# Sums of squares ahead of the last tile's turning, and spare products ahead of the first

**Trace summary.** How to read it: one execution, slowest core, us unless ns; L and a number is a source line. 1 busy time by engine, 2 the same in 40 slices (tenths; PEclk the granted TensorE clock), 3 DMA queues, 4 the chain that set the end, 5 groups by cost and what they waited for, 6 DMA issues and landing times. The chain is left out here.

```text
span 3035.0 us, 28837 instructions
## 1 busy us (share of the span) xinstructions
PE 2395.5 (79%) x10620; PEld 1205.1 (40%) x10620; DVE 1378.3 (45%) x3209; ACT 544.3 (18%) x1381; POOL 755.6 (25%) x628
## 2 busy tenths in 40 slices
PE   8999897877877787789999988787767676655556
PEld 5755443333333333256877554444323233111111
DVE  4252310000000000065433766667876777777775
ACT  3132100000000000032121312222222222222221
POOL 0000000000000000012401433333444444545553
PEclk9989999999999999989999999998878888777777
DMA  4104899999999999741335999999999999999998
GB/s 151 35 14 169 335 426 426 426 427 426 427 426 426 426 426 426 300 160 56 110 127 194 413 426 425 426 426 424 404 425 426 426 426 427 423 426 419 416 423 343
DMA packets 141403, 1051.89 MB, mean 347 GB/s; under 512 B 22272, under 2 KB 25424, under 8 KB 50768
## 3 DMA queue, kind: packets, MB, share of 16 engines
q0 software_dynamic: 82944, 545.32, 43.0%
q1 hardware_dynamic: 58320, 504.73, 40.4%
HBM read 1054.16 MB, written 20.97 MB: 354 GB/s over the span
## 5 line engine op out<-in xcount | busy, mean ns | idle before, releaser
L2377 PE MATMUL psum<-peer_ring,peer_block 128*64 128x512 f32 x2040 | 624.9, 745 | 381.6 <-DVE peer_block L2710 381.4
L2221 POOL DMA_INDIRECT peer_ring<-in_peer_uv,peer_pick x512 | 617.5, 1206 | 852.7 <-PE psum L2377 644.4
L2662 DVE CUSTOM_DVE_ANT_0 peer_ring<-peer_ring,sb_rows 128x1024 f32<-128x1024 f32 x512 | 627.0, 1225 | 350.3 <-DMA peer_ring<-in_peer_uv,peer_pick 345.6
L1199 PE MATMUL psum<-ffn1w_w,sb_y 128*64 128x512 f32 x1632 | 385.3, 627 | 100.4 <-DMA ffn1w_w<-in_w_up 65.4
L2377 PEld LDWEIGHTS psum<-peer_ring,peer_block 128*64 128x64 f32 x2040 | 144.0, 157 | 773.5 <-DVE peer_block L2710 564.4
L1244 DVE TENSOR_TENSOR sb_y<-psum,sb_y 128x512 f32<-128x512 f32 x32 | 22.1, 691 | 854.3 <-ACT sb_y L1227 854.3
L1199 PEld LDWEIGHTS psum<-ffn1w_w,sb_y 128*64 128x64 f32 x1632 | 140.4, 144 | 343.6 <-issue 342.1
L1299 POOL DMA_INDIRECT expert_rows<-sb_tiles,ffn_block_tok x32 | 32.2, 1006 | 870.7 <-ACT sb_tiles L1233 844.0
L2500 ACT ACTIVATE peer_acts<-peer_dots 128x2 f32<-128x2 f32 x255 | 51.9, 203 | 1022.3 <-DVE peer_dots L2662 1022.2
L1220 PE MATMUL psum<-ffn1w_w,moe_hT 128*64 128x512 f32 x832 | 184.3, 594 | 29.0 <-DVE moe_hT L1249 29.0
L1633 PE MATMUL psum<-sb_y,sb_tiles 128*128 128x256 f32 (+1 forms) x608 | 158.9, 419 | 0.2 <-ACT mix_Q L1863 0.2
(11 more groups left out here) (473 smaller groups left out, 2801.3 us busy)
## 6 DMA issues: line engine op xcount, KB each, us to landing
ffn1w_w<-in_w_gate SPq DMA_DIRECT2D x52, 2048.0 KB, 38.4
ffn1w_w<-in_w_down SPq DMA_DIRECT2D x52, 2048.0 KB, 38.9
ffn1w_w<-in_w_up SPq DMA_DIRECT2D x50, 2048.0 KB, 37.5
sb_tiles<-in_w_in2b SPq DMA_DIRECT2D x56, 512.0 KB, 6.3
sb_tiles<-in_w_query SPq DMA_DIRECT2D x30, 512.0 KB, 7.6
sb_rows<-in_w_up SPq DMA_DIRECT2D x7, 2048.0 KB, 36.1
moe_w_late<-in_w_up SPq DMA_DIRECT2D x7, 2048.0 KB, 40.9
sb_tiles<-in_w_out SPq DMA_DIRECT2D x24, 512.0 KB, 3.5
```

What stands on the lines that cost most here:

```text
L1199: last = nc.tensor.matmul(ps[r, bank], xT[:, u, k, r], weights(slots[half], k, F, 0, F), start=k == 0, stop=k == KD - 1)
L2221: pool.indirect_dma_start(out=ring[:, slot], out_offset=None, in_=A["peer_uv"], in_offset=bass.IndirectOffsetOnAxis(ap=pick[:, i, j:j + 1] ...
L2377: last = nc.tensor.matmul(ps[PART * a:PART * a + PART, BANK[i] + c], block_of[:, b % BLOCKS, a], ring[:, slot, D + 512 * c:D + 512 * (c + 1)],
L2662: dve.tensor_tensor_reduce(ring[:, n % RING, 0:D], ring[:, n % RING, 0:D], hr[:, FAN * (i % 2) + x], 1.0, 0.0, ALU.mult, ALU.add, dots[:, ...
```

**Old kernel.**

| | us |
|---|---|
| time, median of 3 | 3032.61 |
| the profiled execution's own time | 3036.88 |
| its span | 3035.0 |
| VectorE's first instruction of the stage (gains, L1461) starts | 1290.26 |
| first turning (L1422) starts | 1295.03 |
| last turning starts | 1302.70 |
| first half's statistics (L1485) start | 1309.48 |
| first half's square root (L1446) starts | 1311.79 |
| second layer's first products (L1643) start | 1315.60 |

**Reference program.**

```python
# end of the first block (512 tokens, D = 1024); every token has two experts
out = zeros.at[slot_tok].add(ys * slot_gate[:, None])      # the experts' results join
h = h + out
x = rmsnorm(h, final_norm)[:, N_META:]                     # first block's result
...
# start of the second block
h = rmsnorm_2(x, norm_mix_g)
proj = h @ w_in
```

**Change tried.** TensorE's queue gets eight products of the identity with 512 columns of `h`, into the last PSUM bank, which the last turning overwrites later. Then it turns tiles 0 to 2, sums the first half's squares, and only then turns tile 3. ScalarE squares tile 0 ahead of weighing tile 3. VectorE does the first half's statistics ahead of the last addition.

```diff
--- before.py
+++ after.py
@@ -1416,15 +1416,26 @@
                                             start=k == 0, stop=k == KD - 1)
                 last.then_inc(summed, 1)
 
-            for i in range(NT):
+            def turn_rows(i):
                 pe.wait_ge(mixed, i + 1)
                 for k in range(KD):
                     last = nc.tensor.transpose(ps[:, 2 * i + k // 4, (k % 4) * P:(k % 4 + 1) * P],
                                                g[i][:, 0, k * P:(k + 1) * P], ident[:])
                 last.then_inc(t_ps, 1)
+
+            def kept_busy(n):
+
+                for m in range(n):
+                    nc.tensor.matmul(ps[:, 7], ident[:], h[:, m % KD, MAIN], start=True, stop=True)
+
+            kept_busy(8)
+            turn_rows(0)
+            turn_rows(1)
+            turn_rows(2)
             pe.wait_ge(gains_ready, 1)
             pe.wait_ge(squared, 2)
             total(0)
+            turn_rows(3)
             pe.wait_ge(squared, 4)
             total(1)
             for n in range(2):
@@ -1436,11 +1447,16 @@
                 act.wait_ge(got[i], 16)
                 act.activation(g[i][:, 1], g[i][:, 1], ACT.Copy, scale=gates[:, 1, i:i + 1]).then_inc(weighed, 1)
 
-            for i in range(NT):
-                weigh(i)
-            for i in range(NT):
+            def squares(i):
                 act.wait_ge(added, i + 1)
                 act.activation(sq[:, :, i * P:(i + 1) * P], tile(h, i), ACT.Square).then_inc(squared, 1)
+
+            for i in range(NT - 1):
+                weigh(i)
+            squares(0)
+            weigh(NT - 1)
+            for i in range(1, NT):
+                squares(i)
             for n in range(2):
                 act.wait_ge(inv4, n + 1)
                 act.activation(r4[:, half(n)], m4[:, half(n)], ACT.Sqrt).then_inc(root4, 1)
@@ -1476,8 +1492,6 @@
                                          in1=g[i][:, 1], op0=ALU.mult, op1=ALU.add).then_inc(mixed, 1)
                 if i >= 1:
                     add(i - 1)
-            add(NT - 1)
-            dve.wait_ge(added, NT)
 
             def statistics(n):
                 c = half(n)
@@ -1501,6 +1515,8 @@
                 dve.sem_inc(xn_ready, 1)
 
             statistics(0)
+            add(NT - 1)
+            dve.wait_ge(added, NT)
             normalized(0)
             statistics(1)
             normalized(1)
```

**Outcome.** Run time stayed within half a per cent, up by 0.17%.

Over 20 runs each the changed kernel took 3037.07 us (median; 3035.27 to 3042.45) and the kernel before 3031.39 us (3029.43 to 3036.22): a ratio of 1.0017, 95% interval 1.0011 to 1.0024, which on 3031.39 us is 3.3 to 7.3 us slower (the medians differ by 5.7).

What follows compares the result with a forecast made beforehand. The joining stage was taken as bound by a chain through VectorE, TensorE and ScalarE. A 3.8 us loss behind the statistics less 0.7 gained in front made 3.1 us later: 3035.7 us, range 3031.0 to 3040.0.

Steps and rivals of the forecast that it cites:

- The gain in front: Joining stage up to the first half's statistics: first sum ends at 1308.8 us against 1309.48, 0.7 us gained.
- The loss behind the statistics: Between first half's statistics and ScalarE's square root: last addition, last square and table load now intervene, with handovers about 3.8 us.
- The spare products' length: TensorE at the stage's opening: 16 records, five done before the clock rises, eleven ending near 1299.5 us; first turning 4.5 us late.
- the sum at the full clock (16 x 0.22 = 3.5): TensorE's sum of the first half's squares, after the second square: 3.5 us at the full clock, ending at 1308.8 us.
- The way to a slower end: Clock falls in TensorE's 3.7 us wait for the last square; second sum and first products at half speed, end near 3040 us.
- a shift of the first products reaches the end nearly one to one: Second layer's first products, from 1315.60 us: TensorE runs without a gap from there, so their shift passes nearly whole to the end.

Runs made afterwards that it cites:

- the order alone: The changed kernel without its eight products of the identity, the changed order of TensorE, ScalarE and VectorE kept: 3032.17 us (median of 11), ratio 1.0008.
- the spare products alone: The kernel before with only the eight products of the identity added ahead of the first turning: 3031.21 us (median of 11), ratio 1.0006.

**Why the prediction was right on the direction, and where its sum was too small.**

The forecast was 3035.7 us, 3.1 us slower than 3032.61, within 0.2%. Measured were 3037.07 against 3031.39 us, a ratio of 1.0017 (1.0011 to 1.0024). Direction and range hold; the sum was too small: 3.1 us against 5.7 (3.3 to 7.3). That the forecast time came within 1.4 us of the median is in part luck, since the three runs it started from lay 1.2 us above the median of 20. The range, 3031.0 to 3040.0 us, had room for no change as well.

**The main cause.** The last tile is now turned behind the first half's sum, in TensorE's queue, and added behind the first half's statistics, in VectorE's. That addition releases the last square, and with it the second half's sum on TensorE, the fold on GpSimd and, in ScalarE's queue, the first square root; the plain sums, which need the fold and stand behind that sum in TensorE's queue, stand ahead of the second layer's first products. From the statistics to those products it took 6.12 us before and 11.74 changed. With the order alone it took 11.98 us, with the spare products alone 6.13. Putting the square root back ahead of the last square brought 0.9 us of it, and cutting the second half's fold 0.9 us: each branch is held by the other, and both by the late addition.

The forecast's sum named only VectorE's order here, but TensorE's holds the addition nearly as long. With the order alone the last turning ended 17.31 us after the opening instead of 14.41, and the addition began at 18.84 instead of 14.45. So of its 4.4 us of delay, VectorE's order put back alone could have undone 1.5. This is read from the timelines; no run put one of the two orders back by itself.

**The gain in front hung on the clock.** The order alone did start the statistics 2.75 us earlier (16.47 us after the stage's opening against 19.22). The spare products alone started them 2.74 us later (21.96). With both they started 1.75 us late (20.97) in the profile of the changed kernel, in which the clock fell ahead of the sum, and 1.28 us early (17.94) in the profile with the second half's fold cut, in which it held; the code up to there is the same. The spare products delay the first addition, from 7.21 to 9.57 us after the opening, and the sum by 2.2 us against the order alone. In time, the order alone gave a ratio of 1.0008 (0.9999 to 1.0017), the spare products alone 1.0006 (0.9997 to 1.0015), both 1.0017: the timing shows the loss of the pair, while the split between the two rests on one profile of each kernel.

**The loss behind the statistics: right.** The forecast put the addition (1.22 us), the square (1.06) and the table load (1.28) with handovers at 3.8 us between statistics and root; the trace has 3.67 (5.98 against 2.31).

**The spare products' length: near.** The forecast let them end 9.2 us after the opening and the first turning begin 4.5 us late; they took 8.65 us and it began 3.7 us late (8.50 us after the opening against 4.77).

**The step that failed: "the sum at the full clock (16 x 0.22 = 3.5)".** The forecast took it that a clock once lifted would stay up until the sum, and so booked 0.7 us of gain. It measured 6.57 us, at 1.2 GHz for most of its length. TensorE had turned three tiles at 2.4 GHz, faster than VectorE mixed and added them, and idled 1.6 us and then 1.2 us for the next mixing and the next square; the granted clock averaged 0.79 in the 2.3 us before the sum and 0.56 in the sum. That put the statistics 1.75 us late where the forecast had them 0.7 us early. It isn't so each time: in the kernel with the second half's fold cut, whose code is the same up to the sum, it ran at the full clock and took 3.69 us. Why the clock holds in one execution and not in another stays open.

**What the forecast left out: the normalizing got longer.** VectorE's eight instructions took 5.12 us instead of 3.25, because the fold on GpSimd, moved behind the late square, now ran under them; with that fold cut they took 3.25 us again. Since TensorE's queue, the other branch, ended 0.74 us ahead of it, this was worth only 0.9 us at the end.

**The way to a slower end** was to be a clock that falls while TensorE waits for the last square. It did fall, but later: it was 1.00 to the end of that wait (3.90 us) and averaged 0.69 over the second sum (1310.3 to 1315.8 us), the sum took 5.41 us, and the first products ran at 2.4 GHz, 14.08 us for 64 records as before. The 3040 us forecast for this case did not come in the median. Four of the 20 runs took 3041.0 to 3042.5 us; none of them was profiled, and three of the 20 of before lie as far above their median (3035.0 to 3036.2).

**From stage to kernel.** The stage lost 7.37 us in the profiled pair and the kernel 3.3 to 7.3. With a clock that holds until the sum, the stage would have been some 2.9 us shorter (6.57 less 3.69), so by estimate those runs lose about 4.5 (7.37 less 2.9); how often the clock holds was not measured. The forecast assumed that a shift of the first products reaches the end nearly one to one, as TensorE runs without a gap from there. It has gaps there (one of 2.72 us ahead of 1412.34 us before), but they are the same in both kernels: the product row that starts 236.4 us behind the first products before (1551.97 us) starts 236.2 to 236.4 us behind them in all six profiles. From there to the end they take 1480.1 to 1483.0 us, the kernel before the longest, and with that much spread one profile of each kernel can't tell whether the loss arrives whole.

**What to carry to other kernels.**

When work is moved behind a wait so that another engine starts earlier, list everything that the moved instruction releases, on every engine, and follow each branch to the end of the stage: here one addition held a square, a root, a sum and a fold, and freeing one branch brought 0.9 us because the other stood nearly as long. Look too at what the moved instruction itself waits for: the addition would have come late by its turning alone. Filler work that lifts TensorE's clock must end before the first real input is there, and the real work behind it should leave no long gaps, or the clock may be gone before the work that was to profit: here the filler alone cost 2.75 us. Where a part's price depends on the clock, forecast it at both levels.

**What the runs showed of the hardware that was not expected.**

**VectorE's instructions with two operands are held up by GpSimd's additions.** Eight VectorE instructions with two operands from on-chip memory, 128x256 each, took 3.25 us with GpSimd idle or nearly so, 5.12 us with one of GpSimd's three fold additions running and the other two beginning under them, and 6.83 us with all three beginning under them; with the second half's fold cut they were back at 3.25. Three of the eight are stretched, to 0.87, 1.48 and 0.94 us in the changed kernel and to 2.58, 1.48 and 0.94 where all three additions begin under them, and each of these ends about 0.3 us after the GpSimd addition beside it (2.35, 1.33 and 0.79 us long); the others take 0.47 to 0.48 us. So a VectorE instruction of this kind that begins while a GpSimd addition runs ends only after it. VectorE's reciprocal, with one operand, took 1.75 us under the fold in the kernel before and 1.75 us with GpSimd idle in the changed one. The Trainium skill, "GPSIMD Engine Reference", Specifications, says that GpSimd's memory interfaces are shared with VectorE and that the contention is with VectorE instructions that run in a two-port mode or have two inputs there; on those with two inputs the traces here agree, with 5.12 and 6.83 against 3.25 us, and no run here shows the two-port mode.

**The clock is not held by a burst.** It rose from 1.2 to 2.4 GHz 2 to 4 us after the spare products began (granted 0.70 in the window 1.9 to 3.9 us after the opening, 1.00 behind it) and was back at 1.2 GHz some 5 us after they ended, although TensorE turned three tiles in between. With the same code up to there, the clock was kept at 2.4 GHz through the first sum in one profile (3.69 us) and lost ahead of it in two (6.57 and 6.66 us). The Trainium skill, "TensorE: Matmul & The Clock Gate", Part 1, says that the throttled clock is the default, that activity lifts it, and that the number of slow products differs between runs of one kernel. The traces agree, with a granted clock of 0.50 ahead of the spare products and 1.00 under them, and with 3.69 against 6.57 us for the same sum.
